# Recurrent unit interleaved with the second input product; dilated keys in the ring, values in the split-weight buffers

**Trace summary.** The page is one execution under the profiler, slowest core; times in us unless marked ns, Lnnn a source line. Parts: engine busy times, 40 slices in busy tenths (PEclk is TensorE's granted clock), DMA queues, the critical chain, the costliest instruction groups (busy, mean ns, idle before and its releaser), DMA issues.

```text
span 3670.3 us, 63061 instructions
## 1 busy us (share of the span) xinstructions
PE 3272.1 (89%) x23462; PEld 3054.3 (83%) x23462; DVE 1828.0 (50%) x2932; ACT 1365.5 (37%) x1923; POOL 55.5 (2%) x102
## 2 busy tenths in 40 slices
PE   8999986897899999999999825569878999999998
PEld 7999973796699999999999813349767999999998
DVE  4444642454465655565654345435445545454453
ACT  4344750344343333333343233224434333333332
POOL 0000000000000000000000001000000000000000
PEclk9999998997799999999999958869977999999999
DMA  5444439642355555464544302065324444444442
GB/s 208 149 139 146 143 124 331 240 150 82 120 178 186 180 175 192 165 206 165 185 157 161 134 18 99 26 205 182 126 82 149 161 160 160 162 160 166 161 163 106
DMA packets 100099, 568.99 MB, mean 155 GB/s; under 512 B 12098, under 2 KB 13250, under 8 KB 46002
## 3 DMA queue, kind: packets, MB, share of 16 engines
q1 hardware_dynamic: 87842, 521.07, 41.3%
q0 software_dynamic: 8720, 37.94, 3.1%
q10 hardware_dynamic: 3456, 8.91, 0.7%
HBM read 552.10 MB, written 15.76 MB: 155 GB/s over the span
## 4 chain that ended last, share of the span: by engine, by line
PE 85%; DVE 4%; ACT 4%; DMA 3%; issue 2%; SPq 1%; DVEq 0%; ACTq 0%; POOL 0%; POOLq 0%
PE ps L566 25%; PE ps L567 24%; PE ps L573 24%; DMA ring<-in_dil_v 1%; PE ps L1366 1%; PE ps L1379 1%; PE ps L767 1%; PE ps L489 1%; DMA ring<-in_dil_k 1%; PE ps L1138 1%; ACT arena L1601 0%; PE ps L1254 0%; PE ps L1237 0%; PE ps L1767 0%; PE ps L977 0%
## 5 line engine op out<-in xcount | busy, mean ns | idle before, releaser
L566 PE MATMUL ps<-x_hi,w_hi 128*128 128x288 f32 (+1 forms) x4560 | 1259.1, 301 | 32.0 <-DVE x_lo L528 20.3
L567 PE MATMUL ps<-x_lo,w_hi 128*128 128x288 f32 (+1 forms) x4560 | 1245.4, 299 | 0.0
L541 ACT ACTIVATE w_hi<-ring 128x1024 fp32r<-128x1024 f32 (+1 forms) x842 | 858.2, 1039 | 958.6 <-PE ps L573 949.0
L549 DVE TENSOR_TENSOR w_lo<-ring,w_hi 128x1024 fp32r<-128x1024 f32 (+1 forms) x842 | 975.3, 1199 | 49.4 <-ACT w_hi L541 49.4
L566 PEld LDWEIGHTS ps<-x_hi,w_hi 128*128 128x128 f32 x4560 | 873.5, 192 | 46.2 <-issue 24.7
L567 PEld LDWEIGHTS ps<-x_lo,w_hi 128*128 128x128 f32 x4560 | 876.9, 192 | 1.8
L573 PE MATMUL ps<-x_hi,w_lo 128*128 128x288 f32 (+1 forms) x4560 | 709.0, 298 | 0.0
L573 PEld LDWEIGHTS ps<-x_hi,w_lo 128*128 128x128 f32 x4560 | 649.4, 190 | 0.0
L566 PE MATMUL ps<-hid_hi,w_hi 128*128 128x288 f32 x2048 | 557.3, 297 | 16.0 <-DVE hid_lo L702 16.0
L567 PE MATMUL ps<-hid_lo,w_hi 128*128 128x288 f32 x2048 | 555.2, 297 | 0.0
L566 PEld LDWEIGHTS ps<-hid_hi,w_hi 128*128 128x128 f32 x2048 | 386.6, 189 | 17.8 <-issue 17.8
(11 more groups left out here) (371 smaller groups left out, 2259.2 us busy)
## 6 DMA issues: line engine op xcount, KB each, us to landing
ring<-in_mlp SPq DMA_DIRECT2D x256, 1024.0 KB, 4.8
ring<-in_ev_w_in SPq DMA_DIRECT2D x56, 1024.0 KB, 5.1
ring<-in_od_w_in SPq DMA_DIRECT2D x37, 1024.0 KB, 4.8
ring<-in_w_out SPq DMA_DIRECT2D x32, 1024.0 KB, 4.9
ring<-in_dil_k SPq DMA_DIRECT2D x32, 640.0 KB, 5.7
ring<-in_dil_v SPq DMA_DIRECT2D x32, 640.0 KB, 6.0
ring<-in_mem_w_kv SPq DMA_DIRECT2D x16, 1024.0 KB, 4.8
cmp_pages<-in_cmp POOLq DMA_DIRECT2D x64, 256.0 KB, 2.9
```

The source lines that it names most:

```text
L541: act.activation(WH[:, (w.chunk + c) % CHUNKS, 0:cw], slot(w.seg, j)[:, half * CH:half * CH + cw], ACT.Copy).then_inc(w_hi, 1)
L549: dve.tensor_tensor(WL[:, (w.chunk + c) % CHUNKS, 0:cw], slot(w.seg, j)[:, half * CH:half * CH + cw], WH[:, (w.chunk + c) % CHUNKS, 0:cw]. ...
L566: pe.matmul(bank, h, hi[:, half * kc + k, 0:cols], start=(half == 0 and k == 0), stop=False)
L567: pe.matmul(bank, h, lo[:, half * kc + k, 0:cols], start=False, stop=False)
```

**Old kernel.**

| what | us |
|---|---|
| time, median of 3 (range) | 3670.06 (3666.41 to 3671.2) |
| the profiled execution: time / span | 3671.91 / 3670.3 |
| layer 1 input product | 1861 to 2100 |
| recurrent unit (last step starts 2207.78) | 2100.9 to 2208.6 |
| normalisation and rotation of 14 heads | 2208.6 to 2246.7 |
| gates, transposes, compressed rows | 2246.7 to 2257.1 |
| dilated sample attention | 545.5 to 671.5 |
| the two matmuls of one recurrent head, at a granted clock of 0.50 | 1.41 + 1.05 |
| load of the dilated table, on the chain at 502.19 | 4.42 |
| VectorE on one head's convolution step, 128x312: one product of column and weight | 0.545 |
| busy share of TensorE / VectorE / ScalarE | 89% / 50% / 37% |

**Reference program.**

```python
def rglru(xb, h0, conv_buf, conv_w, conv_b, w_a, b_a, w_i, b_i, lam):
    xc = conv_b + sum(xin[:, j:j + t] * conv_w[j] for j in range(CONV_W))
    r = sigmoid(einsum('ntbi,bij->ntbj', xr, w_a) + b_a)      # 8 blocks of 128 x 128
    i = sigmoid(einsum('ntbi,bij->ntbj', xr, w_i) + b_i)
    log_a = -LRU_C * r * softplus(-lam)
    a = exp(log_a)
    b = sqrt(-expm1(2.0 * log_a)) * (i * xc)
    _, h = lax.associative_scan(combine, (a, b), axis=1)      # h = a * h_before + b

def odd_project(xn, pos, w_in, q_g, k_g):
    cq, kcm, vcm, ksl, vsl, kwn, vwn, gt, lx, ly = split(xn @ w_in)
    q = rope(rmsnorm(cq, q_g), pos) * HEAD_DIM ** -0.5        # 8 heads, and 6 key heads likewise
    gates = sigmoid(gt)

def even_mixer_sample(...):                                   # per sample: 640 cached rows of keys and values used
    kx = concat([buf_k, dk]); vx = concat([buf_v, dv])
    dil_o = dilated_attention(dq, kx, vx, q_idx)
```

**Change tried.** In layer 1 the order of the product's 37 output tiles becomes gates, the recurrent input `LX`, its gate `LY`, then queries, keys and values. Between the units, TensorE, ScalarE and VectorE now do the gates' sigmoid (unit 1), one recurrent head every second unit (3 to 17), the whole-tensor steps (units 18 to 29), and the normalisation and rotation of one head a unit from unit 24, the last two both behind unit 36. The whole-tensor scan is cut in two. The recurrent weights are loaded to a place of their own, not through the ring. The stores of `lx` and `lru_h` and the loads of the tables of the sparse attention are issued by GpSimd once all tiles of the product are evicted. In the dilated attention the keys keep the four ring slots, and the values go to four slots laid over the split-weight buffers; the loads start once the tiles of the product are evicted, and go in the order keys 0, values 0, keys 1, then keys b+2 ahead of values b+1.

```diff
+OD_ORDER = [GT] + list(range(LX, LX + 8)) + list(range(LY, LY + 8)) + list(range(LX))
...
-            s.dil_first = ring.segment(4)
-            s.dil_seg = ring.segment(8 * (NB - 1), (1,) * 8)
-            s.dil_last = ring.segment(4)
+            s.dil_seg = ring.segment(SLOTS * NB)
...
+        QTILES = list(range(NQ, NQ + H)) + [KCM, KCM + 1, KSL, KSL + 1, KWN, KWN + 1]
+        QSLOT = list(range(24, 37)) + [36]
...
+            def rates(p):
+                act.wait_ge(sem("mix_sum"), MIXED + p + 1)
+                if p > 1:
+                    act.wait_ge(sem("mix_prep"), MIXED + p - 1)
+                act.activation(q_rs[p % 2], PS[:, 6 + p % 2, 0:T], ACT.Ln, scale=1.0 / HD, bias=EPSC).then_inc(sem("mix_ln"), 1)
+                act.wait_ge(sem("mix_ln"), MIXED + p + 1)
+                act.activation(q_rs[p % 2], q_rs[p % 2], ACT.Exp, scale=-0.5).then_inc(sem("mix_rstd"), 1)
...
+                for p in range(14):
+                    if QSLOT[p] == u:
+                        rates(p)
+                        if p + 1 < 14:
+                            squares(p + 1)
+
+        def odd_pe(pe, w, groups):
+            for u in range(w.n):
+                unit_pe(pe, w, u, 0, XH, XL, T, groups)
...
+                if u >= 3 and u % 2 == 1 and u < 3 + 2 * H:
+                    h = (u - 3) // 2
+                    pe.wait_ge(sem("lru_xc"), h + 1)
+                    if h:
+                        pe.wait_ge(sem("lru_sig"), h)
+                    pe.matmul(PS[:, 4, 0:LW], l_w[:, h * P:(h + 1) * P], l_xc, start=True, stop=True)
+                    pe.matmul(PS[:, 5, 0:LW], l_w[:, (H + h) * P:(H + h + 1) * P], l_xc, start=True, stop=True).then_inc(sem("lru_mm"), 1)
+                for p in range(14):
+                    if QSLOT[p] == u:
...
+                        pe.matmul(PS[:, 4 + p % 2, 0:T], q_rot[QRUN[p]], BIG[:, QTILES[p], :], start=True, stop=True).then_inc(sem("mix_rot"), 1)
+                        pe.matmul(PS[:, 6 + p % 2, 0:T], ONES, q_sq[p % 2], start=True, stop=True).then_inc(sem("mix_sum"), 1)
...
+            for u in range(w.n):
+                dve.wait_ge(w_used, multiplied(w, u, 0))
+                if u == 28:
+                    dve.wait_ge(sem("lru_scan"), 2)
+                dve.tensor_tensor(BIG[:, OD_ORDER[u], :], PS[:, (w.tile + u) % 4, 0:T], RMS[:, 0:T], ALU.mult).then_inc(tile_free, 1)
+                if u + w.ahead < w.n:
+                    weights_dve(dve, w, u + w.ahead, 0)
+                if u == 1:
+                    log_rates()
+                if u >= 2 and u % 2 == 0 and u < 2 + 2 * H:
+                    dve.wait_ge(tile_free, w.tile + 4 + u)
+                    if u > 2:
+                        dve.wait_ge(sem("lru_la"), 1 + (u - 2) // 2)
+                    convolved((u - 2) // 2)
+                if u >= 3 and u % 2 == 1 and u < 3 + 2 * H:
+                    gated((u - 3) // 2)
...
-                    fill(s.dil_first, lambda j, it: dil_loads(s.dil_first, j, 0, None))
-                    fill(s.dil_seg, lambda j, b: dil_loads(s.dil_seg, j, b + 1, b))
-                    fill(s.dil_last, lambda j, it: dil_loads(s.dil_last, j, None, NB - 1))
+                    after_tiles(sp, s.w_in)
...
+                    dil_keys(0)
+                    dil_values(0)
+                    dil_keys(1)
+                    with sp.Fori(0, NB - 2) as b:
+                        dil_keys(b + 2)
+                        dil_values(b + 1)
+                    dil_values(NB - 1)
...
+            after_tiles(pool, od.w_in)
+            pool.dma_start(o["lx"], BIG[:, LX:LX + H, :]).then_inc(outs_out, 16)
+            pool.wait_ge(sem("lru_done"), 1)
+            pool.dma_start(o["lru_h"], l_r[:, :, :]).then_inc(outs_out, 16)
+            pool.wait_ge(outs_out, out_value["lru"])
+            pool.dma_start(ODT[:, 0:N_PWT], a["nsa_tab"]).then_inc(tables_in, 16)
+            pool.dma_start(ODT[:, N_PWT:N_END], a["pw"]).then_inc(tables_in, 16)
+            after_odd(pool)
...
-                    lin_pe(pe, s.w_in, groups(4))
+                    odd_pe(pe, s.w_in, groups(4))
                     after_tiles(pe, s.w_in)
-                    lru_pe(pe, s.lru)
-                    pe.wait_ge(sem("lru_done"), 1)
-                    pe.sem_inc(ring_used, 1)
-                    prep_pe(pe, s.prep, T, True)
-                    after_prep(pe, s.prep[-1][0])
+                    after_odd(pe)
                     gate_pe(pe)
```

More of the change, by code:

```diff
@@ L379, in build @@
         SPARE = at("spare", [P, SLOTS, SLOT], ZW)
+        spare_full, spare_used = [sem(f"spare_full{i}") for i in range(SLOTS)], sem("spare_used")
         MX = BIG[:, 16:16 + KT, 0:NM]
@@ L1222, in dil_pe, with scores @@
         def dil_pe(pe):
-            def scores(b, seg, r):
+            def scores(b):
+                seg = ev.dil_seg
                 pe.wait_ge(sem("dil_q"), b + 1)
@@ L1323, in first @@
                 queries(0)
-                biased(0, ev.dil_first.used(3))
+                biased(0, ev.dil_seg.used(3))
                 exponents(0)
@@ L1421, in mdec_dve @@
             chain.leave(NB // MSTEP)
-        (l_xin, l_xc, l_wa, l_wi, l_par, l_sp, l_s, l_inv) = carve([LW + 3, LW, P, P, 320, 8 * 8, 8, H * LW])
         L_CONV, L_H0, L_CW, L_CB, L_BA, L_BI, L_LAM = 0, 192, 256, 288, 296, 304, 312
         l_r, l_i = (ODT[:, i * H * LW:(i + 1) * H * LW].rearrange("p (h t) -> p h t", h=H) for i in range(2))
-        l_a = A[:, 5888:5888 + H * LW].rearrange("p (h t) -> p h t", h=H)
+        l_w, l_xin, l_xc = (bigf[:, 10 * T + a_:10 * T + b_] for a_, b_ in ((0, 2048), (2048, 2051 + LW), (2051 + LW, 2051 + 2 * LW)))
@@ new lines, in build @@
+        l_a = bigf[:, 11 * T:11 * T + H * LW].rearrange("p (h t) -> p h t", h=H)
+        htf = HT[:, :, :].rearrange("p k t -> p (k t)")
+        l_inv, l_par, l_sp, l_s = (htf[:, a_:b_] for a_, b_ in ((0, 2496), (2496, 2816), (2816, 2880), (2880, 2888)))
+        q_rot = [htf[:, i * P:(i + 1) * P] for i in range(4)]
+        q_t1, q_t2 = (htf[:, 4 * P + i * T:4 * P + (i + 1) * T] for i in range(2))
+        q_sq, q_rs = ([htf[:, 4 * P + (2 + 2 * k + i) * T:4 * P + (3 + 2 * k + i) * T] for i in range(2)] for k in range(2))
@@ L1429, in seqs, with odd_act @@
+        QTILES = list(range(NQ, NQ + H)) + [KCM, KCM + 1, KSL, KSL + 1, KWN, KWN + 1]
+        QRUN = [0] * H + [1, 1, 2, 2, 3, 3]
+        QGAIN = [G_OD + i for i in range(14)]
+        MIXED = 2 * H
+        QSLOT = list(range(24, 37)) + [36]
         def seqs(ap):
             return ap.rearrange("p (b t) -> p b t", t=7)
-        def lru_act(act, st):
+        def odd_act(act, w):
             lam = l_par[:, L_LAM:L_LAM + 8]
[L1435 to L1488, removed]
@@ new lines, in odd_act @@
+            for u in range(w.n):
+                if u + w.ahead < w.n:
+                    weights_act(act, w, u + w.ahead, 0)
+                if u == 1:
+                    act.wait_ge(tables_in, table_value["lru"])
+                    act.activation(l_sp[:, 0:8], lam, ACT.Abs).then_inc(sem("lru_abs"), 1)
+                    act.wait_ge(sem("lru_abs"), 1)
+                    act.activation(l_sp[:, 8:16], l_sp[:, 0:8], ACT.Exp, scale=-1.0).then_inc(sem("lru_e"), 1)
+                    act.wait_ge(sem("gate_rows"), 1)
+                    g = GROW[:, :, :].rearrange("p i c -> p (i c)")
+                    act.activation(g[:, 0:48], PS[:, 6, 0:48], ACT.Exp, scale=-1.0)
+                    act.activation(g[0:NS, 48:72], PS[0:NS, 6, 48:72], ACT.Exp, scale=-1.0).then_inc(sem("gate_exp"), 1)
+                if u >= 3 and u % 2 == 1 and u < 3 + 2 * H:
+                    h = (u - 3) // 2
+                    act.wait_ge(sem("lru_mm"), h + 1)
+                    act.activation(l_r[:, h, :], PS[:, 4, 0:LW], ACT.Sigmoid, bias=l_par[:, L_BA + h:L_BA + h + 1])
+                    act.activation(l_i[:, h, :], PS[:, 5, 0:LW], ACT.Sigmoid, bias=l_par[:, L_BI + h:L_BI + h + 1]).then_inc(sem("lru_sig"), 1)
+                if u == 18:
+                    act.wait_ge(sem("lru_la"), 1 + H)
+                    act.activation(l_a[:, :, :], l_r[:, :, :], ACT.Exp).then_inc(sem("lru_exp"), 1)
+                if u == 19:
+                    act.wait_ge(sem("lru_exp"), 1)
+                    act.activation(l_r[:, :, :], l_r[:, :, :], ACT.Tanh, scale=-1.0).then_inc(sem("lru_tanh"), 1)
+                if u == 20:
+                    act.wait_ge(sem("lru_tanh"), 1)
+                    act.activation(l_inv, l_r[:, :, :].rearrange("p h t -> p (h t)"), ACT.Ln, bias=1.0).then_inc(sem("lru_ln"), 1)
+                if u == 21:
+                    act.wait_ge(sem("lru_ln"), 1)
+                    act.activation(l_inv, l_inv, ACT.Exp, scale=-1.0).then_inc(sem("lru_inv"), 1)
+                if u == 22:
+                    act.wait_ge(tile_free, w.tile + 4 + OD_ORDER.index(LY + H - 1) + 1)
+                    ly = BIG[:, LY:LY + H, :]
+                    act.activation(ly, ly, ACT.Gelu_apprx_tanh).then_inc(sem("lru_gelu"), 1)
```

(167 more changed lines are left out.)

74 lines of the change are left out of this document (33 added, 41 removed).

**After the run.** Run time went down by 3.3%.

The kernel takes 3550.41 us, the median of four runs (3539.01 to 3558.79), against 3670.18 us before (3666.41 to 3671.2). The ratio is 0.9673, 95% interval 0.9645 to 0.9701: faster by about 120 us.

What follows compares the result with a forecast made beforehand. It took layer 1 to be bound by TensorE's full product plus a mostly waiting stretch behind it, and the dilated samples by transfers. 3670 - 104 (layer 1) - 10 (dilated) = 3556 us, between 3535 and 3582.

Steps and rivals of the forecast that it cites:

- The stretch in which TensorE mostly waits disappears: Layer 1, behind the product: recurrent unit and head normalisation fit into VectorE's and ScalarE's idle time, taking 147 us off the path.
- The matmuls come back at about 1.0 us a pair: Layer 1 product: fourteen pairs for heads and eight for recurrent unit and gates add some 23 us on TensorE.
- Densest units leave TensorE waiting 3 us: Layer 1 product: units with the convolution and the scans make TensorE wait some 3 us.
- A tail of two heads, 9 us: Behind unit 36 of layer 1: the last two pairs, with ScalarE's logarithm and exponential twice in a row, about 9 us.
- Stores and tables started late: Layer 1: stores, then the sparse table, start only at the product's end and land some 8 us past the tail.
- Sum of the layer 1 part: Layer 1 gain: 147 - 23 - 9 - 3 - 8 = 104 us.
- Dilated part: Dilated attention: early values 0 and eight slots save 14 us, collision with the dilated table costs about 4; net 10 us.
- The price of being slower: Interleaved units: TensorE waiting on ScalarE and VectorE over 5 us in each of 30 units, about 3690 us; slower, chance 0.02.

**Why the prediction was right.**

The main cause of the 120 us gained is that in layer 1 the recurrent unit and the normalisation of 14 heads left the path: their work for VectorE and ScalarE fits into time in which TensorE is busy with the product anyway. With that half of the change alone the kernel took 3562.65 us, 106 us less than before. The other half (for the dilated attention: eight slots instead of four, the first values loaded ahead) alone took 3647.01 us, 21.7 us less. Within the layer 1 half most is the recurrent unit: with it between the units and all 14 heads behind the product, the stretch from the product's start to the sparse attention was still 69.8 us shorter than before, against 105.7 with the heads between the units too; and most of those 35.9 us come from the new form of the heads, which behind the product took 68 us where the old form took 38.1.

Step by step, with 3556 us forecast (3535 to 3582) and 3550.41 measured:

- The stretch in which TensorE mostly waits disappears, minus 147 us. Right: TensorE was busy 40 of 147 us, from 2100 to 2247 us, at a granted clock of 0.61. Afterwards it is busy 262.4 of the product's 263 us, with VectorE's work there up from 103 to 171 us. ScalarE's went up by 77 us, from 81 to 158, and not by the 47 of the forecast: with a logarithm and an exponential for each head in turn, it loads a table 25 times there for the heads (32.1 us). It had the time, so this cost nothing.
- The matmuls come back at about 1.0 us a pair, 23 us. The price was right: a unit with a head's pair repeats after 7.41 us against 6.43 without, two units with a recurrent head after 13.90 instead of 12.86. The sum counted all 14 heads, though the last two pairs stand behind the product and are in the tail's 9 us too. From the last input split to its end the product grew from 240.4 to 261.7 us, by 21.4.
- Densest units leave TensorE waiting 3 us. They did not: the only wait in the product's records, 2.9 us, stands before its first unit, as in the kernel before. The pairs and the gates come to 12 x 0.98 + 8 x 1.05 + 0.7 = 20.9 us, which leaves about 0.5 us for every wait.
- A tail of two heads, 9 us. Measured 8.9 (2096.22 to 2105.07). In the changed kernel it lies hidden beside the transfers; with these taken off the path it is seen there, 8.9 us again.
- Stores and tables started late, 8 us past the tail. The mechanism was right and the size small by 3 to 4 us: the 1.2 MB store took 13.6 us with the stretch's transfers at 372 GB/s, instead of 10.0, and the last load behind it 8.5. With the stores and tables issued inside the product, nothing else changed, the stretch became 11.6 us shorter, and the kernel took 3532.64 us.
- Sum of the layer 1 part: 104 us forecast, 105.7 by the traces, 106 with this half alone. Misses of both signs cancel in it.
- Dilated part, net 10 us: 14 less for values 0 ahead (7) and eight slots (7), 4 back for the table. This is the term that was mis-sized, by a factor of two: the stage fell by 24.0 us, not 14, and the 4 us lost to the later landing of the dilated table (8.4 us against 4.4) came as forecast. Of the 24 us, values 0 gave some 8 and the seven samples behind the first some 16, so it is the slots that were undersized. I had taken a DMA share of 0.88 as nearly full. But bytes moved per unit of that share also rose: at shares of 0.92 and 1.01 the same 64 us moved 330 and 409 GB/s, so a sample took 12.65 us instead of some 15.5. The order of the loads is a condition for this and not its cause: both kernels load the keys of a sample ahead of the values of the one before, as they are used. With the two exchanged and nothing else changed, the stage took 139.9 us instead of 102.0, and the kernel 3582.45 us.
- The price of being slower was summed wrongly: over 5 us in each of 30 units is 150 us on top of 3556, or 3706 us and not 3690, and 3.8 us a unit would already have used up the gain. Nothing hung on it, as no such waits came.

That the total came within 6 us is in part luck. The two stages gained 125.7 us by the traces (105.7 + 24.0 - 4.0), 12 more than forecast, and the medians only 119.8. What takes back the difference is not known; single runs of the changed kernel differ by 20 us.

The Trainium skill, HBM Reference, Specifications (TRN2), gives about 358 GB/s as a core's share of memory bandwidth with both cores of a pair streaming, and about 425 GB/s for a core that streams alone. By the first, the stage before, at 330 GB/s, had hardly anything to gain; by the second it had. The trace agrees with the second: this kernel, on one core, held 409 GB/s for 64 us.

The profiled execution gained 133 us, 13 more than the medians. Beside the two stages one piece of it is seen: the layer 0 product ended at 494 to 495 us in this and one other trace and at 499 in the others, in code that the change does not touch, with a granted clock from 100 to 200 us of 0.98 here and 0.95 before. That belongs to no part of the change. What sets this spread was not tried.

**What to carry to other kernels.**

When a stage of small dependent steps follows a product that keeps TensorE full, price the interleaving by what TensorE itself must do (1.0 us a pair here), provided the other engines' work fits into one unit's time. A head that takes 5.0 us in a bare chain, 1.28 us of it a load of ScalarE's table, adds 0.98 us there, with both of its table loads hidden. After such a move look at what was hidden behind the old stage: here a store and a table load, which had cost nothing, became 11.6 us of path until they were issued earlier. More slots pay where the transfers are the limit, but on a queue that issues in order one wait in front holds back every load behind it: do not put a load whose slot comes free late ahead of one whose slot is free and which is needed sooner. Whether the slot or the use should decide where the two disagree was not tried; here both put the keys first.

**What the runs showed of the hardware.**

- Eight slots filled against the order of use were slower than four filled in it: 139.9 us against 126.0. I had expected 115 to 120.
- Eight loads of 640 KB in flight instead of four moved 409 GB/s instead of 330, and each took nearly twice as long to land (11.1 to 11.4 us against 6.0).
- A share of the DMA engines' busy time near 0.9 is not a share of the possible rate. 0.92 went with 330 GB/s and 1.01 with 409, with the same 640 KB loads.
- A load of a ScalarE table took 1.283 us in each of the 27 cases in which the heads stood behind the product, and the exponential started right behind it: logarithm, 1.28, exponential, with gaps of some 0.02 us. The Trainium skill, ScalarE: Activation LUTs, What ACT_TABLE_LOAD costs, gives about 1283 ns for the load and 1380 ns more for a drain; the first agrees, and no such second part is seen here. The Trainium skill, ScalarE: Activation LUTs, Table sets: the hidden batching unit, has one set that holds logarithm and exponential both, with one load for the two; this program as compiled loads a table at every change between them. Behind the product 14 of the 27 loads, 18.0 of 68 us, lay on the path, and the others ran while TensorE worked.
